# The last step of a decoder-layer kernel, written out with another order of products

**Profile.** One profiled execution on the slowest core, in us unless ns is written; L12 is line 12 of the kernel. 1 busy time (PEld: TensorE's weight loads), 2 busy tenths in 40 slices (PEclk: granted clock), 3 DMA queues, 4 the chain that ended last, 5 costly groups with the idle time before them and its releaser, 6 DMA issues.

```text
span 470.1 us, 8576 instructions; the slowest of 8 cores (456.9 to 470.1 us)
## 1 busy us (share of the span) xinstructions
PE 417.6 (89%) x2500; PEld 207.4 (44%) x2500; DVE 297.8 (63%) x613; ACT 239.5 (51%) x319; POOL 215.3 (46%) x304
## 2 busy tenths in 40 slices
PE   2788879797889799887999999999999999999684
PEld 1434344353334355443445454445455554545331
DVE  1497688776527294844559595959594857585534
ACT  3548566764154365535446464646465655555322
POOL 1393156511525554644545454555554646262400
PEclk9999998999899899989899999999999999999978
DMA  7999984992273434138635353535334020201011
GB/s 203 320 310 311 302 290 144 287 326 104 101 224 114 152 82 99 60 92 241 184 114 180 112 180 112 181 111 182 111 113 167 3 102 1 89 2 46 22 46 45
DMA packets 49372, 68.94 MB, mean 147 GB/s; under 512 B 3376, under 2 KB 33072, under 8 KB 49328
## 3 DMA queue, kind: packets, MB, share of 16 engines
q1 hardware_dynamic: 49328, 68.40, 46.3%
HBM read 54.75 MB, written 13.63 MB: 145 GB/s over the span
## 4 chain that ended last, share of the span: by engine, by line
PE 65%; DMA 12%; issue 6%; DVE 5%; POOL 4%; ACT 4%; SPq 3%; DVEq 0%; POOLq 0%; ACTq 0%
PE ps_z L534 33%; PE ps_g L617 11%; PE ps_g L632 8%; DMA s_stage<-w_in 6%; PE ps_g L641 2%; SPq L335 2%; DMA s_stage<-w_gate 2%; DMA s_stage<-st 1%; PE ps_z L894 1%; DMA s_x<-x 1%; PE ps_t L623 1%; DMA s_xst<-xT 1%; PE ps_g L677 1%; POOL s_stat L1627 1%; PE ps_t L545 1%
## 5 line engine op out<-in xcount | busy, mean ns | idle before, releaser
L534 PE MATMUL ps_z<-s_win,s_xt 128*128 128x512 bf16 x952 | 230.4, 390 | 13.6 <-ACT s_win L925 5.6
L534 PEld LDWEIGHTS ps_z<-s_win,s_xt 128*128 128x128 bf16 x952 | 90.9, 99 | 119.7 <-issue 29.5
L617 PE MATMUL ps_g<-s_wout,s_xt 128*128 128x512 bf16 x256 | 61.6, 386 | 3.6 <-ACT s_xt L1002 2.7
L632 PE MATMUL ps_g<-s_wgate,s_xt 128*128 128x512 bf16 x256 | 57.8, 379 | 2.2 <-ACT s_xt L1010 1.5
L1225 DVE TENSOR_TENSOR s_tmp<-ps_z,s_rope 128x512 f32<-128x512 f32 x34 | 23.5, 690 | 33.7 <-PE ps_z L534 33.6
L617 PEld LDWEIGHTS ps_g<-s_wout,s_xt 128*128 128x128 bf16 x256 | 24.1, 99 | 30.7 <-issue 6.4
L632 PEld LDWEIGHTS ps_g<-s_wgate,s_xt 128*128 128x128 bf16 x256 | 24.1, 98 | 29.1 <-issue 2.5
L1265 DVE TENSOR_TENSOR s_sc<-ps_g,s_dd 128x512 bf16<-128x512 f32 x16 | 11.0, 690 | 40.7 <-PE ps_g L567 40.5
L1018 ACT ACTIVATE s_ba<-ps_g 128x1024 f32<-128x1024 f32 x16 | 16.4, 1024 | 39.9 <-PE ps_g L632 39.9
L1002 ACT ACTIVATE s_xt<-ps_t 128x1024 bf16<-128x1024 bf16 x17 | 17.4, 1023 | 36.8 <-PE ps_t L608 36.8
L1608 POOL TENSOR_SCALAR s_stat<-s_stat 128x1 f32<-128x1 f32 x17 | 9.6, 565 | 56.2 <-DVE s_stat L1236 56.2
(11 more groups left out here) (143 smaller groups left out, 690.7 us busy)
## 6 DMA issues: line engine op xcount, KB each, us to landing
s_x<-x SPq DMA_DIRECT2D x17, 512.0 KB, 6.4
s_stage<-w_in SPq DMA_DIRECT2D x17, 512.0 KB, 12.0
yp<-s_x SPq DMA_DIRECT2D x15, 512.0 KB, 3.0
s_xst<-xT SPq DMA_DIRECT2D x13, 512.0 KB, 5.4
s_stage<-st SPq DMA_DIRECT2D x20, 256.0 KB, 5.5
s_ba<-w_in SPq DMA_DIRECT2D x7, 512.0 KB, 12.0
s_stage<-w_out SPq DMA_DIRECT2D x7, 512.0 KB, 7.6
s_stage<-w_gate SPq DMA_DIRECT2D x6, 512.0 KB, 7.6
```

The costliest lines, as they stand in the source:

```text
L534: m = e.matmul(out=zb(pos, nb), lhsT=A[sl(pos)][:, k, :], rhs=win[:, k, nb * 512:(nb + 1) * 512], start=(k == 0), stop=(k == 7))
L617: m = e.matmul(out=gb(og(pos) + n), lhsT=A[sl(pos)][:, k, :], rhs=wout[:, k, n * 512:(n + 1) * 512], start=(k == 0), stop=(k == 7))
L632: m = e.matmul(out=gb(og(pos) + n), lhsT=A[sl(pos)][:, k, :], rhs=wgate[:, k, n * 512:(n + 1) * 512], start=(k == 0), stop=(k == 7))
```

**Timings so far.**

| what | value |
|---|---|
| time, median of 3 runs | 475.26 us (468.55 to 481.56) |
| the profiled execution | 471.68 us |
| its span on the slowest core | 470.1 us (cores 456.9 to 470.1) |
| busy: PE, DVE, ACT, POOL | 417.6, 297.8, 239.5, 215.3 us |
| chain that ended last: PE, DMA, issue | 65%, 12%, 6% |
| granted TensorE clock, cores | 0.968 to 0.993 |

**Task.**

```python
h = rms_norm(x, norm_pre)
z = h @ w_in                       # 1024 -> 3584 = 7 blocks of 512
su, sv = gelu(z0), gelu(z1)        # blocks SU, SV
a_out = silu(sg) * su * (W_s @ layer_norm(sv) + b)     # 128x128 per group
q, k = rotary(rq), rotary(rk)      # blocks ZQ, ZK
o, s_final = retention(q, k, rv)   # scores, state update; block ZV
b_out = silu(rg) * group_norm(o)   # block RG
mix = concat(a_out, b_out) @ w_out             # "out" product
x = x + rms_norm(mix, norm_post)
x = x + sigmoid(x @ w_ple_gate) * (p @ w_ple_proj)     # "gate" and "ple" products
```

**Modification.** The main loops of all four engines end one step earlier (at position 15), and the step of position 16 is written out. In it the z blocks of the last tile take the order ZQ, ZK, SV, ZV, SU, SG, RG. The out product of tile 15 stands behind all z blocks, and its gate product behind the out product of tile 16, in two halves around the first transposes of the last x. The gate product of tile 16 goes into the two z banks (`ZZ`) where before it went into `gb(2)`, `gb(3)`. The 16 unused products are dropped. ScalarE, VectorE and GpSimd get their work in the matching order; the square sum of tile 15 is taken in two halves (`lsq`), and the transposed x of tile 16 is copied ahead of the tanh of tile 15.

```diff
--- before.py
+++ after.py
@@ -30,7 +30,8 @@
 Z_ORDER = ([(p, ZQ) for p in range(4)] + [(p, ZK) for p in range(4)] + [(p, SV) for p in range(4)]
            + [(p, SU) for p in range(4)] + [(p, ZV) for p in range(4)] + [(p, RG) for p in range(4)]
            + [(p, SG) for p in range(4)]
-           + [(p, nb) for p in range(4, NPOS) for nb in (ZQ, ZK, ZV, SV, SU, RG, SG)])
+           + [(p, nb) for p in range(4, NCH) for nb in (ZQ, ZK, ZV, SV, SU, RG, SG)]
+           + [(NCH, nb) for nb in (ZQ, ZK, SV, ZV, SU, SG, RG)])
 Z_AT = {b: i for i, b in enumerate(Z_ORDER)}
 Z_DONE = {SU: "z_su", SV: "z_sv", SG: "z_sg", ZQ: "z_q", ZK: "z_k", ZV: "z_v", RG: "z_rg"}
 Z_FREE = {SU: "su", SV: "sv", SG: "sg", ZQ: "rotq", ZK: "rotk", ZV: "vb", RG: "g2"}
@@ -182,7 +183,7 @@
             return {n: st.enter_context(nc.semaphore(eng + "_" + n)) for n in names.split()}
 
         pe_s = sems("pe", "xt z_su z_sv z_sg z_q z_k z_v z_rg qkt qt7 sc u o sgu mxt out x1t gate ple si so su7 tout tple tx1 tgate")
-        act_s = sems("act", "sq xta wa vb sv su sg g2 qk qk7 sbf mx dump x1 th s0a so tsq tx1a tth")
+        act_s = sems("act", "sq xta wa vb sv su sg g2 qk qk7 sbf mx dump x1 th s0a so lsq tsq tx1a tth")
         dve_s = sems("dve", "ident xtd wd rotq rotk st6 mv svn vx sc S gst gmv ot mixa d x1 x1b th y vm km s1 sgb wsT wsTs td tx1 tx1b tg ty")
         pool_s = sems("pool", "mhalf ms rstd rms e2 dd qr kr vh ve rs sgm mixb gve grs ms2 rstd2 pt xt s0p vx7 tms")
         d_stg = [st.enter_context(nc.semaphore("d_stg%d" % i)) for i in range(NSTG)]
@@ -810,7 +811,7 @@
                         e.wait_ge(dve_s["ot"], pos)
                     s_upd(upd.pop(0))
 
-            for pos in range(5, NPOS):
+            for pos in range(5, NCH):
                 u = pos - 1
                 z(pos, ZQ)
                 sgu(u)
@@ -876,43 +877,79 @@
                 if pos == SPOS:
                     s_otr()
             last = NCH
-            e.wait_ge(act_s["dump"], last)
-            e.wait_ge(dve_s["d"], last)
-            gate(last - 1)
+            s = sl(last)
+            z(last, ZQ)
+            sgu(last - 1)
+            e.wait_ge(act_s["dump"], last - 1)
+            e.wait_ge(dve_s["d"], last - 1)
+            gate(last - 2)
+            z(last, ZK)
+            e.wait_ge(dve_s["mixa"], last)
+            e.wait_ge(dve_s["S"], prompt_tiles(last - 1))
+            ple(last - 2)
+            z(last, SV)
+            e.wait_ge(act_s["x1"], last - 1)
+            qktr(last)
+            z(last, ZV)
+            e.wait_ge(dve_s["th"], last - 1)
+            scores(last)
+            mixtr(last - 1)
+            z(last, SU)
+            uu(last)
+            e.wait_ge(dve_s["ot"], last)
+            oo(last)
+            z(last, SG)
             e.wait_ge(dve_s["sc"], last + 1)
             sgu(last)
-            e.wait_ge(dve_s["mixa"], last + 1)
-            e.wait_ge(dve_s["S"], prompt_tiles(last))
-            ple(last - 1)
-            e.wait_ge(act_s["x1"], last)
+            z(last, RG)
+            e.wait_ge(act_s["th"], last - 1)
+            out_half(last - 1, 0)
+            out_half(last - 1, 1)
+            e.wait_ge(act_s["mx"], last)
             mixtr(last)
-            s = sl(last)
             e.wait_ge(act_s["mx"], last + 1)
             e.wait_ge(act_s["sg"], last + 1)
+            e.wait_ge(act_s["g2"], last + 1)
             for n in range(2):
                 for k in range(8):
                     m = e.matmul(out=ZZ[:, n * 512:(n + 1) * 512], lhsT=A[s][:, k, :], rhs=wout[:, k, n * 512:(n + 1) * 512], start=(k == 0), stop=(k == 7))
                 m.then_inc(pe_s["tout"], 1)
+            x1tr(last - 1)
+            e.wait_ge(dve_s["d"], last)
+            e.wait_ge(act_s["x1"], last)
+            for k in range(8):
+                e.matmul(out=gb(og(last - 1)), lhsT=A[sl(last - 1)][:, k, :], rhs=wgate[:, k, 0:512], start=(k == 0), stop=(k == 7))
+            e.wait_ge(dve_s["mixa"], last + 1)
+            e.wait_ge(dve_s["S"], prompt_tiles(last))
+            ple(last - 1)
+            e.wait_ge(dve_s["tx1b"], 1)
+            for k in range(4):
+                m = e.transpose(out=PTv[:, k, :], in_=QK[s][:, k, :], identity=identb[:])
+            m.then_inc(pe_s["tx1"], 1)
+            for k in range(8):
+                m = e.matmul(out=gb(og(last - 1) + 1), lhsT=A[sl(last - 1)][:, k, :], rhs=wgate[:, k, 512:1024], start=(k == 0), stop=(k == 7))
+            m.then_inc(pe_s["gate"], 1)
+            e.wait_ge(dve_s["td"], 2)
+            e.wait_ge(act_s["tx1a"], 1)
+            for mm in range(2):
+                for k in range(4):
+                    e.matmul(out=ZZ[:, mm * 512:(mm + 1) * 512], lhsT=A[s][:, k, :], rhs=wgate[:, k, mm * 512:(mm + 1) * 512], start=(k == 0), stop=False)
+                if mm == 0:
+                    e.wait_ge(dve_s["tx1b"], 2)
+                    for k in range(4, 8):
+                        m = e.transpose(out=PTv[:, k, :], in_=QK[s][:, k, :], identity=identb[:])
+                    m.then_inc(pe_s["tx1"], 1)
             e.wait_ge(act_s["th"], last)
             e.wait_ge(pool_s["pt"], last + 1)
-            for n in range(2):
+            for mm in range(2):
                 for k in range(2):
-                    m = e.matmul(out=gb(n), lhsT=PT[s][:, k, :], rhs=wple[:, k, n * 512:(n + 1) * 512], start=(k == 0), stop=(k == 1))
+                    m = e.matmul(out=gb(mm), lhsT=PT[s][:, k, :], rhs=wple[:, k, mm * 512:(mm + 1) * 512], start=(k == 0), stop=(k == 1))
                 m.then_inc(pe_s["tple"], 1)
-            e.wait_ge(dve_s["ot"], last + 1)
-            for k in range(16):
-                e.matmul(out=gb(4), lhsT=identb[:], rhs=wout[:, k % 8, 0:512], start=True, stop=True)
-            e.wait_ge(dve_s["th"], last)
-            for n in range(2):
-                e.wait_ge(dve_s["tx1b"], n + 1)
-                for k in range(4 * n, 4 * n + 4):
-                    m = e.transpose(out=PTv[:, k, :], in_=QK[s][:, k, :], identity=identb[:])
-                m.then_inc(pe_s["tx1"], 1)
-                e.wait_ge(act_s["tx1a"], n + 1)
-                for mm in range(2):
-                    for k in range(4 * n, 4 * n + 4):
-                        m = e.matmul(out=gb(2 + mm), lhsT=A[s][:, k, :], rhs=wgate[:, k, mm * 512:(mm + 1) * 512], start=(k == 0), stop=(k == 7))
-                    m.then_inc(pe_s["tgate"], 1)
+            e.wait_ge(act_s["tx1a"], 2)
+            for mm in range(2):
+                for k in range(4, 8):
+                    m = e.matmul(out=ZZ[:, mm * 512:(mm + 1) * 512], lhsT=A[s][:, k, :], rhs=wgate[:, k, mm * 512:(mm + 1) * 512], start=False, stop=(k == 7))
+                m.then_inc(pe_s["tgate"], 1)
 
         def act_program(e):
             wa = act_s["wa"]
@@ -1154,20 +1191,34 @@
                 if pos != SPOS and TILE[pos] < NCH - 1:
                     sbf(pos)
             last = NCH
-            th(last - 1)
+            s = sl(last)
+            th(last - 2)
+            sv(last)
+            qk(last)
+            vb(last)
+            mx(last - 1)
+            su(last)
+            sg(last)
+            g2(last)
+            q = last - 1
+            for n in range(2):
+                e.wait_ge(pe_s["out"], 2 * q + n + 1)
+                e.activation(out=flat(QK[sl(q)][:, 4 * n:4 * n + 4, :]), in_=gb(og(q) + n), func=AF.Square,
+                             accum_out=ssq2(q) if n == 0 else sc_(q, 62, 63)).then_inc(act_s["lsq"], 1)
             mx(last)
-            s = sl(last)
             for n in range(2):
                 e.wait_ge(pe_s["tout"], n + 1)
                 e.activation(out=flat(QK[s][:, 4 * n:4 * n + 4, :]), in_=ZZ[:, n * 512:(n + 1) * 512], func=AF.Square,
                              accum_out=ssq2(last) if n == 0 else sc_(last, 62, 63)).then_inc(act_s["tsq"], 1)
+            x1(last - 1)
             for n in range(2):
                 e.wait_ge(pe_s["tx1"], n + 1)
                 e.activation(out=A[s][:, 4 * n:4 * n + 4, :], in_=PTv[:, 4 * n:4 * n + 4, :], func=AF.Copy).then_inc(act_s["tx1a"], 1)
-            e.wait_ge(dve_s["y"], last)
+                if n == 0:
+                    th(last - 1)
             for m in range(2):
-                e.wait_ge(pe_s["tgate"], 2 + m + 1)
-                e.activation(out=BA[1][:, m * 512:(m + 1) * 512], in_=gb(2 + m), func=AF.Tanh, scale=0.5).then_inc(act_s["tth"], 1)
+                e.wait_ge(pe_s["tgate"], m + 1)
+                e.activation(out=BA[0][:, m * 512:(m + 1) * 512], in_=ZZ[:, m * 512:(m + 1) * 512], func=AF.Tanh, scale=0.5).then_inc(act_s["tth"], 1)
 
         def dve_program(e):
             wd = dve_s["wd"]
@@ -1537,11 +1588,28 @@
                     vx(pos)
             last = NCH
             s = sl(last)
+            rot(last, ZQ)
+            ot(last - 1)
+            sgb(last - 1)
+            mixa(last - 1)
+            rot(last, ZK)
+            thm(last - 2)
+            st6(last)
+            mv_(last)
+            scm(last)
```

(35 more changed lines are left out.)

**After the run.** The edit saved 1.4% of the run time.

| what | before | after |
|---|---|---|
| time, median of 5 runs | 469.77 us (467.78 to 481.56) | 463.05 us (460.88 to 474.14) |
| ratio of the comparable runs | | 0.9856, 95% interval 0.9808 to 0.9904 |
| span of the profiled execution, slowest core | 470.1 us | 461.5 us |
| cores | 456.9 to 470.1 us | 455.3 to 461.5 us |

The change made the kernel faster by 6.7 us in the medians, 1.4%, between 1.0% and 1.9% by the interval. Two of the five executions after had one die at a clearly lower clock and are not in the ratio.

What follows compares the result with a forecast made beforehand. TensorE bounds the steady part, a chain of small dependent steps the tail. 11.0 us gained less 0.7 lost is 10.3, with more waits about 9.5 us (2.0%): 463.5 us, range 457 to 470.

Steps and rivals of the forecast that it cites:

- The holes in the tail: Behind the last z blocks: the previous tile's products fill TensorE's idle 3.06 us (ple product) and 1.37 us (last output product).
- The clock: In the last output product: 16 matmuls at full clock take 3.5 us, before 5.91 us; worth 2.3 us.
- The start of the last out product: Last tile's chain: z blocks end at 434.5 us, mix about 438.1, last output product at 443.5, 11 us earlier.
- one new wait in the step: Among the last tile's z blocks: a wait of about 0.8 us for ScalarE's gelu enters.
- From the last out product to the end: To the last gate's first half 10.2 us, before 9.5; from the last tanh to the end unchanged.
- The filler: The 16 unused products ahead of the last gate: they stood in a wait, so dropping them gives nothing.
- The way to the other side: In-order queues couple two tiles: z blocks wait at each bank, clock falls, some 12 us lost, 477 us; slower: 0.04.

**Why the prediction was right, and where its sum was off.**

**The main cause.** TensorE's queue is in order, and in the kernel before the small spatial gating product of the last tile stood behind the gate product of tile 15. It started at 25.8 us after the mark (the start of the gating product of tile 15, which both kernels share) and the last out product at 32.1 us. Now it starts at 17.2 us, and tile 15's out product fills the time in which VectorE, ScalarE and GpSimd finish the mix; the last out product starts at 24.8 us. The tail, from the mark to the end, went from 51.3 to 44.8 us on cores with full clock. Three tests show it. In the kernel before, moving only the gating product ahead of tile 15's gate product took the tail to 48.4 us, 2.9 us less (ratio of the times 0.9912). In the kernel after, moving only that product behind tile 15's out product brought it back to 49.8 to 51.4 us: the last out product started 3.7 us later, and the rest was the clock. In the kernel after, putting only the out product of tile 15 back between the z blocks started the last out product 2.0 us later, and took the tail to 48.4 to 49.5 us with the clock.

**The time.** The prediction said 463.5 us; the median is 463.05 us. It also spoke of a gain of about 9.5 us, 2.0%, and of even chances to pass 2%. Measured are 6.7 us and 1.4% (1.0% to 1.9%). That the time fits to 0.5 us is luck. 463.5 and a gain of 9.5 make a start of 473.0 us, which the prediction does not name (it had a median of 475.26 and a profiled execution of 471.68); the median before is 469.77 us in five executions. The start was 3.2 us too high and the gain 2.8 us too large, and the two cancel. The gain is the part to learn from.

**The holes in the tail.** The prediction named 3.06 us ahead of the ple product and 1.37 us ahead of the last out product, and held that tile 15's products would fill them. Right for the first: it is gone, and with it the 1.5 us ahead of tile 15's gate product (which now waits 1.3 us behind the last out product). The second is not filled; TensorE waits 1.61 us there for ScalarE's copy, and the prediction's own sum has that wait, as 1.4 us for the copy. In all, of 6 us idle between the z blocks and the last out product 1.6 us are left. Putting the out product alone back between the z blocks opened a hole of 2.88 us. The prediction did not say why the first hole was there: the gating product stood behind the gate product, and to swap these two alone is worth 2.9 us.

**The clock, the first mis-sized term.** The prediction counted 2.3 us for the last out product, which took 5.91 us on the slowest core and 3.6 us at full clock. Where it occurs the term is as counted: 2.3 us in the product and 2.6 us in the tail, since the transposes ahead of it were slow too. But it occurred on three of eight cores in the profiled execution. There the tail gained 9.1 us, on the other five 6.5 us, and since the slowest core at full clock took 468.4 of the 470.1 us, the fall cost the kernel about 1.7 us in that execution. A view of one core was taken for the kernel.

**The start of the last out product, the second.** The prediction put the end of the last out product 11.0 us earlier: 2.3 us of clock and 8.7 us of order. The order gave 7.3 us (35.7 to 28.4). Of the 1.4 us between, 0.3 are the slow transposes, which belong to the clock, and 1.1 are lateness: the last out product was to end 27.3 us after the mark and ends at 28.4. It starts with the z blocks. The prediction had them end at 434.5 us, 18.3 us after the mark of that trace; they end at 19.3. It also read the end of the z blocks before as 434.85 us, which is where the chain that ended last leaves them; by the timeline they last to 436.5 us, 20.4 after the mark. It counted one new wait in the step, about 0.8 us for ScalarE's gelu. TensorE waits three times, 1.4 us together, and not for the gelu: 0.36 us for GpSimd's rotated k, 0.42 for ScalarE's copy of the transposed q and k, and 0.66 for GpSimd's scaling of v (vh). From there on the steps take what was forecast. To repair the lateness there would gain little: with vh moved ahead in GpSimd's queue the z blocks ended 0.77 us earlier, but the mix came 0.7 us later, and the last out product started at 25.0 us instead of 24.8.

**From the last out product to the end.** Forecast 0.7 us more, because tile 15's gate and the ple products lie there now; measured 0.7 us more (15.7 to 16.4). Right.

**The filler.** "It stood in a wait and gives nothing" was half right. It cost nothing by its place, but with only the 16 unused products left out of the kernel before, the tail grew by 1.5 us, since the clock fell to 1.2 GHz in the wait that they had filled. In the changed kernel the last stretch keeps a granted clock of 0.99 without it.

**The way to the other side.** Waits at each z bank, and a clock that falls in them, were to cost 12 us. They cost 1.4 us of idle TensorE, and the clock stayed at 1.00. The danger was real, though behind the z blocks and not at their banks: with the out product put back between them, or the gating product put behind it, TensorE stood idle for 2.9 or 3.6 us ahead of the transposes, and the clock fell on all eight cores.

**The z order** (SV one place earlier, SG ahead of RG, with the other engines' queues to match) is worth 1.3 us at full clock: with only that order undone in the kernel after, the tail was 46.1 to 46.4 us there. The parts, 2.9 us for the gating product alone and 1.3 us for the order, overlap with the 2.0 us of the out product and are not to be added up as a budget. The shares of tile 15's gate product behind the last out product, and of the last gate product in the z banks, were not measured alone.

**What to carry to other kernels.**

Where a pipeline drains, look in the in-order queue for a short product that starts the last tile's chain and stands behind a long one of the tile ahead; move it forward, and put the long ones into the waits that are left. Compare tails on all cores from a mark that both kernels share: heads that differ by 11 us hide a gain of 6.5 us. Before dropping filler products, see that real work takes their place, and before counting a clock dip, see how many cores have it, and whether the slowest of the others leaves it anything to cost.

**What the runs showed of the hardware.**

The granted clock of TensorE fell on some cores and not on others at the same place of the same program. In the kernel before three of eight cores ran the last out product at 1.2 GHz (granted 0.60 in that stretch on one of them), after idle times of 1.52, 3.06 and 1.37 us; the other five had the same idle times. The kernel that differs from it only behind that product, by the unused products left out, had the same idle times again and fell on four cores, and on others: 0 to 3 instead of 4, 5 and 7. With the out product put back between the z blocks, idle times of 2.88 us ahead of the transposes and 1.48 us ahead of the product, all eight fell; with the gating product first in the kernel before, 1.71 and 1.37 us, none did. The total idle time does not order these cases, since the kernel before has the most of them and fewer cores that fell; what decides it stays open. The Trainium skill, in "TensorE: Matmul & The Clock Gate", section "What's actually happening", says that the array's clock is gated down unless activity releases it, and that the moment of a change varies from run to run. The first agrees with this trace (TensorE was busy for 6.11 of the 12 us in which the clock fell); the second fits cores that differ, but no run here shows its cause.

VectorE and GpSimd held each other up. GpSimd's scaling of v takes 1.04 us in the steady steps and took 2.12 us when it started with VectorE's add of 128x1024 f32 (429.12 and 429.13); moved ahead it took 1.04 us again, the add 1.60 instead of 1.21 us, and GpSimd's next operation 1.08 instead of 0.22 us. VectorE's operation behind the add took 1.26 us in the kernel after, started at 430.26 us while the scaling still ran, and 0.55 us with the scaling moved ahead. The Trainium skill, "SBUF — State Buffer", section "SBUF: two separate sides", says that the two share a port pair that one instruction holds to its end while the other is blocked. The trace agrees: in the kernel after the scaling ended 0.90 us behind the end of that add, near the 1.04 us that it takes when run alone.
